# Compression keys evacuated into both copies, the convolution gate in two halves, and three small moves in a six-layer decoder kernel

**Profile.** One profiled execution on the slowest core, in us unless ns is written; L12 is line 12 of the kernel. 1 busy time (PEld: TensorE's weight loads), 2 busy tenths in 40 slices (PEclk: granted clock), 3 DMA queues, 4 the chain that ended last, 5 costly groups with the idle time before them and its releaser, 6 DMA issues. The chain is left out here.

```text
span 2375.8 us, 30601 instructions
## 1 busy us (share of the span) xinstructions
PE 2262.7 (95%) x11015; PEld 1878.4 (79%) x11015; DVE 1520.5 (64%) x1996; ACT 1268.3 (53%) x1716; POOL 75.6 (3%) x183
## 2 busy tenths in 40 slices
PE   7989999999999999999899999999999988999998
PEld 6877888878888788888788877778777767788787
DVE  6655455555556645576555566667888665769887
ACT  5654434554434443456454455446777565457775
POOL 5000000000000000020000000000000010000000
PEclk9999999999999999999999999999999999999999
DMA  6404555425555455551355543357999523459996
GB/s 207 163 2 160 187 185 176 159 73 196 192 180 182 152 189 185 174 184 54 126 176 193 183 161 135 121 193 274 357 365 360 194 89 107 160 178 363 361 368 234
DMA packets 237472, 457.17 MB, mean 192 GB/s; under 512 B 16168, under 2 KB 143436, under 8 KB 237356
## 3 DMA queue, kind: packets, MB, share of 16 engines
q1 hardware_dynamic: 236844, 455.23, 55.4%
q0 software_dynamic: 448, 0.41, 0.1%
q10 hardware_dynamic: 64, 0.02, 0.0%
HBM read 454.55 MB, written 1.05 MB: 192 GB/s over the span
## 5 line engine op out<-in xcount | busy, mean ns | idle before, releaser
L2015 DVE TENSOR_TENSOR tail<-raw,head 128x2048 fp32r<-128x2048 f32 (+2 forms) x267 | 597.8, 2240 | 266.1 <-ACT head L1534 264.4
L940 PE MATMUL bank<-head,xh 128*128 128x512 f32 (+1 forms) x1640 | 642.1, 392 | 20.9 <-DVE xl L2079 6.4
L942 PE MATMUL bank<-head,xl 128*128 128x512 f32 (+1 forms) x1640 | 633.5, 386 | 0.0
L941 PE MATMUL bank<-tail,xh 128*128 128x512 f32 (+1 forms) x1640 | 632.8, 386 | 0.0
L1534 ACT ACTIVATE head<-raw 128x2048 fp32r<-128x2048 f32 (+2 forms) x267 | 500.7, 1877 | 228.0 <-PE bank L942 151.6
L2163 DVE TENSOR_TENSOR tail<-raw,head 128x2048 fp32r<-128x2048 f32 x120 | 275.1, 2292 | 196.7 <-ACT head L1659 196.7
L940 PEld LDWEIGHTS bank<-head,xh 128*128 128x128 f32 x1640 | 309.2, 189 | 84.0 <-issue 7.3
L942 PEld LDWEIGHTS bank<-head,xl 128*128 128x128 f32 x1640 | 308.9, 188 | 61.3
L941 PEld LDWEIGHTS bank<-tail,xh 128*128 128x128 f32 x1640 | 309.3, 189 | 57.8
L1659 ACT ACTIVATE head<-raw 128x2048 fp32r<-128x2048 f32 x120 | 230.0, 1917 | 100.8 <-PE bank L1031 100.8
L940 PE MATMUL bank<-head,slot_xh 128*128 128x512 f32 x448 | 181.1, 404 | 1.1 <-DVE tail L2015 1.1
(11 more groups left out here) (419 smaller groups left out, 2770.5 us busy)
## 6 DMA issues: line engine op xcount, KB each, us to landing
raw<-in_moe_w_gate_dram SPq DMA_DIRECT2D x98, 512.0 KB, 4.7
raw<-in_moe_w_up_dram SPq DMA_DIRECT2D x98, 512.0 KB, 6.2
raw<-in_moe_w_down_dram SPq DMA_DIRECT2D x92, 512.0 KB, 5.1
raw<-in_ffn_w_gate_dram SPq DMA_DIRECT2D x88, 512.0 KB, 3.7
raw<-in_ffn_w_up_dram SPq DMA_DIRECT2D x88, 512.0 KB, 4.6
raw<-in_ffn_w_down_dram SPq DMA_DIRECT2D x88, 512.0 KB, 3.8
side<-in_moe_w_down_dram SPq DMA_DIRECT2D x36, 512.0 KB, 5.4
side<-in_moe_w_gate_dram SPq DMA_DIRECT2D x30, 512.0 KB, 4.7
```

The lines of the kernel that those rows point to most:

```text
L940: nc.tensor.matmul(y, x0, cols(head), start=start, stop=False)
L941: nc.tensor.matmul(y, x0, cols(tail), start=False, stop=False)
L942: return nc.tensor.matmul(y, x1, cols(head), start=False, stop=stop)
L2015: nc.vector.tensor_tensor(tail[:, s, 0:width], raw_at(n)[:, 0:width], head[:, s, 0:width].bitcast(F32), ALU.subtract).then_inc(tail_made, 1)
```

**Timings so far.**

| what | value |
|---|---|
| median time of 3 runs | 2379.13 us |
| the profiled execution's own time | 2377.57 us |
| its span | 2375.8 us |
| TensorE matmul busy | 2262.7 us, 95% |
| VectorE busy | 1520.5 us, 64% |
| ScalarE busy | 1268.3 us, 53% |
| GpSimd busy | 75.6 us, 3% |
| TensorE clock granted, mean | 0.99 |
| DMA, mean | 192 GB/s |

**Task.**

```python
def nsa_mixer(h, w_in, w_out, pos_k, pos_v, k_w1, k_w2, v_w1, v_w2):
    ...
    q, k_c, v_c, k_s, v_s, k_w, v_w, gates = jnp.split(h @ w_in, NSA_SPLITS, axis=-1)
    ...
    n_cmp = (S_ - CMP_BLOCK) // CMP_STRIDE + 1
    cmp_idx = jnp.arange(n_cmp)[:, None] * CMP_STRIDE + jnp.arange(CMP_BLOCK)[None, :]

    def compress(kv, pos, w1, w2):
        blk = kv[:, cmp_idx] + pos[None, None, :, None, :]
        blk = jnp.moveaxis(blk, 3, 2).reshape(B_, n_cmp, G, CMP_BLOCK * dh)
        return jax.nn.gelu(blk @ w1) @ w2

    kc = compress(k_c, pos_k, k_w1, k_w2)
    vc = compress(v_c, pos_v, v_w1, v_w2)
    ...

def short_conv_mixer(h, w_in, conv_w, w_out):
    d = h.shape[-1]
    b_gate, c_gate, u = jnp.split(h @ w_in, 3, axis=-1)
    z = c_gate * u
    y = lax.conv_general_dilated(
        z, conv_w[:, None, :].astype(z.dtype), window_strides=(1,),
        padding=[(CONV_WIDTH - 1, 0)],
        dimension_numbers=('NWC', 'WIO', 'NWC'), feature_group_count=d)
    return (b_gate * y) @ w_out

def hierarchical_moe(h, w_group, b_group, w_expert, b_expert, w_gate, w_up, w_down):
    ...
    def expert_block(args):
        xb, cb = args
        gate = jnp.einsum('td,edf->tef', xb, w_gate)
        up = jnp.einsum('td,edf->tef', xb, w_up)
        act = jax.nn.silu(gate) * up * cb[..., None].astype(xb.dtype)
        return jnp.einsum('tef,efd->td', act, w_down)
    ...
```

**Modification.** Five things. The evacuation of the first chunk of the compressed attention writes keys and values doubled into `side` itself, and GpSimd's copies go. VectorE adds the positions of keys and of values, in 8 instructions of four dimensions instead of 16 with three, and GpSimd adds none. The router's weights are split in front of the first layer's output projection instead of in the late setup (they and the rotary angles move to other columns of `z`, so that they stay whole so long). The convolution gate is made in two halves: the first while the last projection runs, the second behind the first piece of the output projection, whose activation tiles start at index 8 and wrap at 12. In the experts the Silu table is loaded ahead of the wait for the norm, and the slot weights are made at expert 1 instead of 4.

```diff
@@ -405,7 +404,8 @@
                 e["stats"](lambda t: h[:, t, :], D)
                 if i % 3 == 0:
                     w_in = a["nsa_w_in"][j]
-                    e["gemm_in"](w_in, 0, KD, [(1024, 512)], zdst)
+                    e["gemm_in"](w_in, 0, KD, [(1024, 512)],
+                                 lambda t, c, w: side[:, t, 0:1024].rearrange("p (n r d) -> p n r d", r=2, d=HD))
                     if i == 0:
                         e["late_setup"]()
                     e["gemm_in"](w_in, 0, KD, [(0, 512)], qdst)
@@ -419,6 +419,8 @@
                     e["gemm_in"](w_in, 0, KD, [(2252, 356)], zdst, between=lambda: e["nsa_keys_values"](j))
                     e["nsa"](j)
                     e["prep"](o_src, KD, None, "o")
+                    if i == 0:
+                        e["last_setup"]()
                     e["gemm_out"](a["nsa_w_out"][j], KD)
                 elif i == 1:
                     e["gemm_in"](a["moba_w_in"][0], 0, KD, [(512 * c, 512) for c in range(4)], zdst)
@@ -431,12 +433,11 @@
                 else:
 
                     for cols, then, half in (((1024, 2048), "conv_product", 0), ((1536,), "conv_taps", 0),
-                                             ((2560,), "conv_product", 1), ((0,), "conv_taps", 1), ((512,), None, 0)):
+                                             ((2560,), "conv_product", 1), ((0,), "conv_taps", 1)):
                         e["gemm_in"](a["conv_w_in"][0], 0, KD, [(c, 512) for c in cols], zdst)
-                        if then:
-                            e[then](half)
-                    e["conv"]()
-                    e["gemm_out"](a["conv_w_out"][0], KD)
+                        e[then](half)
+                    e["gemm_in"](a["conv_w_in"][0], 0, KD, [(512, 512)], zdst, between=lambda: e["conv"](0))
+                    e["gemm_out"](a["conv_w_out"][0], KD, first=8, between=lambda: e["conv"](1))
                 if i == 3:
                     e["load_memory"]()
                 e["prep"](h_src, KD, G_FFN + 8 * i, "h")
...
@@ -660,6 +661,8 @@
 
         def as_dst(x, dst):
 
+            if len(dst.shape) == 4 and dst.shape[1] == 8:
+                return over(x.rearrange("p (n d) -> p n d", d=HD), dst.shape, 2)
             return x if len(dst.shape) == 2 else x.rearrange("p (g r d) -> p g r d", r=NSA_R, g=2)
 
         def copies_of(dst, scale):
...
@@ -712,18 +715,15 @@
                     at = (R_POSK, R_POSV)[kind] + 16 * j + 8 * jh
                     x = kT[lo:lo + HD, 4 * kind:4 * kind + 4, :].rearrange("p g (c j s) -> p j g c s", j=8, s=2)
                     y = blk[lo:lo + HD, jh, :, 64 * kind:64 * kind + 64].rearrange("p j (g c) -> p j g c", g=4)
-                    for g in range(NSA_G):
-                        ins = engine.tensor_tensor(y[:, :, g, 0:15], x[:, :, g, jh:jh + 15, s],
-                                                   over(rT[lo:lo + HD, at:at + 8], [HD, 8, 15], 2), ALU.add)
-                if s == 0:
-                    between(ins)
+                    ins = engine.tensor_tensor(y[:, :, :, 0:15], x[:, :, :, jh:jh + 15, s],
+                                               over(rT[lo:lo + HD, at:at + 8], [HD, 8, 4, 15], 2, 3), ALU.add)
             return ins
 
         nothing = lambda *x, **y: None
-        plan = dict.fromkeys(("load_memory", "setup", "late_setup", "prep", "stats", "norm_memory_keys", "memory_keys", "nsa_blocks",
+        plan = dict.fromkeys(("last_setup", "load_memory", "setup", "late_setup", "prep", "stats", "norm_memory_keys", "memory_keys", "nsa_blocks",
                               "nsa_split", "nsa_compress", "nsa_gelu", "nsa_queries", "nsa_hidden", "nsa_keys_values", "nsa", "moba_flips", "conv_product", "conv_taps", "conv", "final_norm", "gmlp_norms", "gmlp_queries",
                               "gmlp_values", "gmlp_mixing", "gmlp", "mla_key_rope", "mla_key_squares", "mla_queries", "mla_flips", "mla"), nothing)
...
@@ -975,24 +975,36 @@
                             between()
                     c.chunk_read(gelu)
 
-            def gemm_out(w, K):
+            def gemm_out(w, K, first=0, between=None):
+                if between:
+                    c.split_base = c.out_base
                 for k in range(0, K, 2):
                     pe.wait_ge(split_tail, c.split_base + k // 2 + 1)
                     pe.wait_ge(tail_made, c.piece + 1)
                     s = c.piece % RING
                     final = k == K - 2
                     order = [(kk, t, hf) for kk in range(2) for t in range(T) for hf in range(2)]
+                    late = None
                     if final:
                         order = [(kk, t, hf) for hf in range(2) for t in range(T) for kk in range(2)]
+                    elif between and not k:
+                        late = (c.chunk - 1) % 2
+                        order = [(kk, t, hf) for t in (1 - late, late) for kk in range(2) for hf in range(2)]
                     for i, (kk, t, hf) in enumerate(order):
-                        ins = three(bank[2 * t + hf][:, :], xh[:, k + kk, t * P:(t + 1) * P],
-                                    xl[:, k + kk, t * P:(t + 1) * P],
+                        if t == late and i == 4:
+                            pe.wait_ge(act_z_read, c.act_z)
+                            pe.wait_ge(dve_z_read, c.dve_z)
+                        x = (first + k + kk) % 12
+                        ins = three(bank[2 * t + hf][:, :], xh[:, x, t * P:(t + 1) * P],
+                                    xl[:, x, t * P:(t + 1) * P],
                                     lambda r: r[:, s, kk * 1024 + hf * 512:kk * 1024 + hf * 512 + 512],
                                     k + kk == 0, k + kk == K - 1)
                         if final and kk == 1 and i < 7:
                             ins.then_inc(output_ready, 1)
                     ins.then_inc(piece_used, 1)
                     c.piece += 1
+                    if between and not k:
+                        between()
                 c.h += 4
                 c.halves = True
 
@@ -1116,7 +1128,9 @@
                 flips([(s, d, m, 1.0) for s, d, m in flips_of_pairs(z, 1536, mkT, 4)])
 
             def nsa_blocks(j):
-                pe.wait_ge(keys_doubled, j + 1)
+                act_n, dve_n = c.chunk_free[c.chunk - 2]
+                pe.wait_ge(act_z_read, act_n)
+                pe.wait_ge(dve_z_read, dve_n)
                 flips(flips_nsa()[0])
 
             def nsa_split(j):
@@ -1243,16 +1257,17 @@
                 pe.wait_ge(conv_in, half + 1)
                 flips(flips_conv()[1][2 * half:2 * half + 2])
 
-            def conv():
-                act_n, dve_n = c.chunk_free[c.chunk - 2]
-                pe.wait_ge(act_z_read, act_n)
-                pe.wait_ge(dve_z_read, dve_n)
-                flips(flips_conv()[0][0:2])
-                pe.wait_ge(act_z_read, c.act_z)
-                pe.wait_ge(dve_z_read, c.dve_z)
-                flips(flips_conv()[0][2:4])
-                c.split_base = c.split
-                c.split += 4
+            def conv(half):
+                if half:
+                    pe.wait_ge(act_z_read, c.act_z)
+                    pe.wait_ge(dve_z_read, c.dve_z)
+                else:
+                    act_n, dve_n = c.chunk_free[c.chunk - 1]
+                    pe.wait_ge(act_z_read, act_n)
+                    pe.wait_ge(dve_z_read, dve_n)
+                    c.out_base = c.split
+                flips(flips_conv()[0][2 * half:2 * half + 2])
+                c.split += 2
 
             def gmlp_norms():
                 pe.wait_ge(ws_loaded, 16)
...
@@ -1385,7 +1401,7 @@
 
                 def weights_of_slots():
                     pe.wait_ge(weights_ready, i + 1)
-                    pe.wait_ge(slot_tails, KD * (i + 1))
+                    pe.wait_ge(picked, i + 1)
                     n = PER_TILE + 1
                     for s in range(4):
                         for t in range(T):
...
@@ -1494,9 +1508,9 @@
                         flip(n - 1)
                     if n in (2, 3):
                         gather(4 * (n - 2))
-                    elif n == WHOLE:
+                    gate_up_piece(n, 1, {1: lambda: gather(4 * (n - 2) + 1)} if n in (2, 3) else {})
+                    if n == 1:
                         weights_of_slots()
-                    gate_up_piece(n, 1, {1: lambda: gather(4 * (n - 2) + 1)} if n in (2, 3) else {})
                     if n == last_of(0) - 2:
                         turn_pick()
                     if n > 1:
...
@@ -1565,6 +1579,8 @@
                 act.wait_ge(gains_banked, 2)
                 nc.scalar.activation(gT[:, EARLY:124], bank[7][:, EARLY:124], ACT.Copy)
                 nc.scalar.activation(rT[:, 0:88], bank[7][:, 128:216], ACT.Copy).then_inc(gains_ready, 1)
+
+            def last_setup():
                 act.wait_ge(small_loaded, 16 * 13)
                 nc.scalar.activation(wrh, wr[:, :, :, :], ACT.Copy).then_inc(router_heads, 1)
 
...
@@ -1730,7 +1748,6 @@
 
```

(89 more changed lines are left out.)

**Effect.** Change in run time: -0.63%.

The changed kernel took 2365.13 us (median of 5 runs, 2361.95 to 2365.99) beside 2379.13 us, 14.0 us less by the medians. The ratio, taken of the means, is 0.9937, with a 95% interval of 0.9924 to 0.9951, so the gain is 15.0 us (12 to 18). Forecast was a gain of 10. A second set of 5 runs of the same kernel, made later, gave a ratio of 0.9938 (0.9924 to 0.9952).

What follows compares the result with a forecast made beforehand. TensorE was taken as the bound, busy 2262.7 of 2375.8 us, so gains come only from its gaps. 5.0 + 3.8 + 2.4 + 1.0 - 0.7 = 11.5 us, less 1.5, gave 2369.1 us (2364.5 to 2374.5).

Steps and rivals of the forecast that it cites:

- the Silu table: Expert layers: loading the table earlier shortens TensorE's 2.7 us wait for the gated product, about 1.2 us per layer, 2.4 in all.
- the slot weights: Expert layers: making them at another expert ends no wait of TensorE and gains nothing.
- the return of the compression blocks: Compressed attention: of TensorE's 5.7 us wait in two places for the tail of the blocks, 5.0 us come back.
- the wait for the whole gate gone: Convolution: the gate's halves move under the last projection and the first output piece, so TensorE's 3.8 us wait goes.
- perhaps 1 of clock: Convolution stretch: the granted clock was 0.86; without the gap perhaps 1 us comes back.
- The fear that VectorE's extra work: Last convolution projection and compression: VectorE's added work makes TensorE wait for tails, time 2384 us; slower was given 0.03.
- The 0.7 us for the router split: First layer: the router split delays the output projection by perhaps 0.7 us, counted as a loss.
- the 1.5 us taken off for waits that return: Whole sum: 1.5 us deducted because a removed wait partly returns as a later one.

**Why the prediction had the direction right and the size too small.**

The main cause of the measured outcome is that TensorE, which bounds the kernel at 95% busy, waits less: its waits summed to 105.5 us before and 92.9 after, 12.6 us less, beside 14.9 us of span and 15.0 us (12 to 18) of time. Beside that the clock gave 1.2 us in the convolution and 1.5 in the last attention layer, where the stretches at 1.2 GHz (half clock) went.

The forecast was a gain of 10.0 us. The step that failed most is the price of the two moves in the expert layers: the Silu table was put at 2.4 us and the slot weights at nothing, and the two layers became 7.8 us shorter in the profiled pair, 7.3 in a second execution of the changed kernel. A second step failed the other way, the return of the compression blocks, 5.0 us forecast and 1.1 measured. That the two errors cancel in part is luck; with the blocks priced right the forecast would have been a gain of 6.

**Convolution, the wait for the whole gate gone, 3.8 us, and perhaps 1 of clock: right.** With the gate put back whole, the wait of 3.8 us for its last split returned, the granted clock over the 30 us around it fell from 1.00 to 0.94, and the stage grew by 5.0 us. The fear that VectorE's extra work in front of the weight tails would make TensorE wait for tails did not come true: the flips, gate and splits of the first half took 0.7 + 1.3 + 1.3 us while the projection ran, and 0.6 us of wait was left there. The page TensorE: Matmul & The Clock Gate of the Trainium skill, section "HAM oscillation — how this bites in real kernels", warns of idle gaps above some length followed by matmuls at half clock; here the trace agrees in kind, with a gap of 3.8 us followed by a stretch at 1.2 GHz, in each of the three executions that have the gap and in none of the five without it.

**Silu table loaded ahead of the norm, 1.2 us per expert layer: right by the waits.** With the load of 1.28 us back at the first Silu, TensorE's wait for the gated product rose from 0.2 to 1.4 us in each layer, and nothing else in the trace there.

**Slot weights made at expert 1 instead of 4, "they end no wait of TensorE: nothing": wrong, and the largest term missed.** The waits of the kernel before held a second wait for the gated product, 1.5 us in each expert layer, which the prediction passed over. The 32 small matmuls of the slot weights, about 3.5 us of TensorE's time, now stand in its place. With them alone moved back to expert 4, the 1.5 us returned in both layers. There they also ran into half clock: pairs of them grew from 0.37 to 0.57 us and the wide matmuls behind from 0.39 to 0.63, for 6.8 us in the first expert layer. But at expert 1 half clock stands right behind them as well: the granted clock from the Silu of expert 1 to that of expert 2 was 0.91 or 0.83 in both layers of all six executions with the move, and 1.00 in the two without it. So the move took the half clock along, and gains by it only where the stretch comes out shorter. The net of the move between two profiles was 3.3 us in the first expert layer (6.7 off at expert 4, 3.4 on at expert 1) and 0.1 in the second (3.5 and 3.4); the timed difference was 2 us, inside its uncertainty. What is shown is the 3.0 us of waits; with the two expert moves alone in the kernel before, the waits fell by 5.5 us and the time by 4.3 (2 to 7).

**Compression blocks, 5.0 us of the 5.7 us wait: wrong, 1.1 us.** VectorE was to add the positions in eight steps of 480 elements in place of sixteen of 120. The step that failed is the price of such an add, taken from a 128x512 subtraction of contiguous operands (0.62 us; eight are 5.0 us, where the prediction wrote 5.2). It took 0.95 us, because it reads elements 64 bytes apart: with contiguous reads the same add took 0.63, with the strided read and a contiguous second operand 0.96. So eight adds cost VectorE 7.6 us where sixteen had cost 7.5, and what moved to VectorE only freed GpSimd, on which nothing hung. That the wait hangs on this price shows in a run whose adds had other operands: where the adds were 1.3 us shorter the gap fell from 2.4 to 1.0 us, and where they were 0.6 shorter from 2.2 to 1.6. The 1.5 us by which the adds start earlier in the first layer (43.1 for 44.6 us) go with the split of the router's weights taken out in front of them; in the last layer, which has no such split, they start at the same place. This cut the first layer's wait from 3.7 to 2.4 us; in the last layer it rose from 2.0 to 2.2. The section "SBUF: two separate sides" of the Trainium skill's page SBUF — State Buffer has the pair of ports shared by VectorE and GpSimd as an exclusive lock for a whole instruction, and the traces agree in part: adds of 120 elements took 0.47 us beside GpSimd and 0.285 alone, though two of them in turn on VectorE would take 0.57, so the two engines were not fully held apart, or GpSimd's own add is the shorter one, which no run shows. The same page states, in "Door 1: The DMA port swizzle", that an access that crosses into a new 16-byte line pays a penalty; that fits the 64-byte stride, 0.96 for 0.63 us, though no run tried other strides.

**The last attention layer's clock, not in the forecast.** It came out 1.5 us faster with its wait for the blocks no shorter. The granted clock there was 0.89 before and 1.00 after; it was 0.89 in all three executions with the convolution's gate whole and 1.00 in all five with the gate in halves, with a gap of 1.6 to 2.2 us there in both kinds. So half clock can follow a gap of 2 us and does not always. With the gate put back whole in the changed kernel, this layer, whose code stayed, lost the 1.5 us again. So the gain comes from the change upstream. By what way is open: when the gap comes is one reading, and no run moved it by itself.

**The 0.7 us for the router split behind the attention and the 1.5 us taken off for waits that return: too much.** From the attention to the end of the first layer the kernel after lost 0.4 us, the most that the split can have cost. The waits of 12.6 us that went did not return as others up to the experts: between the touched stages the two traces keep their distance within 0.2 us for hundreds of microseconds. Only in the expert layers, where ScalarE also waits for weights, does it drift: in the second one the gain of 2.1 us up to expert 6 shrank to 0.8 at the end in the profiled pair.

Summed anew by the traces: 1.5 - 0.4 (first attention and the split) + 5.0 (convolution) + 1.5 (last attention, clock) + 7.0 and 0.8 (experts) - 0.5 (stages between them) = 14.9 us. The forecast had 2.4 us for the two expert layers, 7.0 + 0.8 here.

**What stays open.** With the table's load alone put back, the kernel lost 7 us of time by the ratios where the waits that the table makes give 2.4; in its profiled execution 4.8 us of waits came, half of them at other places and without a known cause, at a clock no lower than the changed kernel's. With the convolution's gate alone put back it lost 7 us, and that is accounted for: 5.0 in the stage and 1.5 in the last attention. The first expert layer of one and the same code gained from 1.7 to 7.0 us between executions, through the clock and the waits for weights and tails, and medians of five to seven runs don't average that out well.

**What to carry to other kernels.**

When one engine is the bound, price each part of a change by that engine's waits, all of them, small ones too: work that must be done somewhere is cheaper by as much of an existing wait as it fills (here 1.5 of its 3.5 us), which is worth looking for even where the move ends no wait by itself. See also whether a half-clock stretch goes away with the work or moves along with it. Take the price of an instruction from one with the same access pattern, and not only the same element count; and see whether an engine that is relieved was waited for at all. Where the difference sought is a few microseconds, read it stage by stage from aligned traces, because the granted clock moves whole executions by as much.

**What the runs showed of the hardware that was not expected.**

- A VectorE add of 480 fp32 elements on 64 partitions took 0.96 us when one input was read in steps of 64 bytes, and 0.63 us when both were contiguous; a second operand repeated by a stride of zero cost nothing.
- The adds of 120 elements took 0.47 us while GpSimd did the same beside them and 0.285 us alone: the two together did 32 in about 7.5 us, and VectorE alone would need 9.1 (an estimate, 32 times 0.285).
- The clock of TensorE fell to 1.2 GHz while it was issuing without a gap, in the middle of 32 matmuls of 8 columns each with a new 128x128 weight (1601.7 us in the kernel with the slot weights at expert 4, with no wait of TensorE in the 30 us ahead). Being busy by the profile did not keep the clock up there. Over all profiled executions a half-clock stretch of 3.4 or 6.8 us came with these matmuls or right behind them in 15 of 16 layers, at expert 1 or at expert 4, wherever they stood.
- A half-clock stretch in a layer whose code stayed came and went with a change upstream (the convolution's gate whole: granted clock 0.89 over 15 us, in halves: 1.00; 1.5 us of time).
